# Dilated attention: a second copy of the queries, ordered by residue class, and exponentials written in place

### What does this kernel compute?

```python
DILATED_PATTERNS = ((128, 1), (512, 4), (2048, 16))   # (window, dilation)

def mixer_dilated(q, k, v):
    ...
    for window, dil in DILATED_PATTERNS:
        o, l = dilated_branch(q, k, v, window, dil)   # keys at multiples of dil, within window/2
    ...
    w = jax.nn.softmax(jnp.stack(lses, 0), axis=0)
    o = jnp.sum(w[..., None] * jnp.stack(outs, 0), axis=0)
```

### Which lines change?

`far_q` keeps a head's queries ordered by residue class; ACT writes it from the same PSUM bank as `qT`, for the first request's two turns. Far scores read it instead of every fourth column of `qT`. It has one buffer for all heads, so its writes wait for the last far scores of the head before, and `turns_at` places the three query turns in steps 5 and 6 (before: steps 4 and 5). `prob` is gone: the exponential writes over `s`, which has three buffers instead of two, and the waits follow.

```diff
--- before.py
+++ after.py
@@ -663,7 +663,8 @@
         parts_q = m.sb("parts_q", [P, 2, NT, 2, HD], F32R)
         qT, kT, kL = m.sb("qT", [P, 2, T], F32R), m.sb("kT", [P, 2, KW], F32R), m.sb("kL", [P, 2, KW], F32R)
         v_far, v_sam = m.sb("v_far", [P, NT0, NHA, VW]), m.sb("v_sam", [P, 2, NHA, VW])
-        s, prob, pT = m.sb("s", [P, 2, 2, WIN]), m.sb("prob", [P, 2, 2, WIN]), m.sb("pT", [P, 2, 4, P])
+        far_q = m.sb("far_q", [P, 4, WIN], F32R)
+        s, pT = m.sb("s", [P, 3, 2, WIN]), m.sb("pT", [P, 2, 4, P])
         ob = m.sb("ob", [P, 2, STEPS, 2, BW])
         warm = m.sb("warm", [P, 1])
         sc = [m.ps(f"sc{i}") for i in range(2)]
@@ -695,7 +696,7 @@
 
         def turns_at(i):
 
-            return range((3 * i + 1) // 2, (3 * i + 4) // 2) if i < 6 else ()
+            return {0: range(0, 2), 1: range(2, 3), 2: range(3, 5), 3: range(5, 6), 5: range(6, 8), 6: range(8, 9)}.get(i, ())
 
         def turns_b_at(i):
             return range(i, i + 1) if i < 7 else range(2 * i - 7, 2 * i - 5)
@@ -823,6 +824,11 @@
 
                     act.wait_ge(scores_ready, STEPS * (h - 1))
                 if what == 2:
+                    if t0 < NT0:
+
+                        if h:
+                            act.wait_ge(scores_ready, STEPS * h - 1)
+                        act.copy(far_q[:, :, t0 * P // 4:(t0 + w) * P // 4], gp[n % 2][:, 0:w * P].rearrange("p (m c) -> p c m", c=4))
                     act.copy(qT[:, h % 2, t0 * P:(t0 + w) * P], gp[n % 2][:, 0:w * P]).then_inc(turn_kept, 1)
                     return
                 c = SAMPLE if t0 == NT0 else PAD + t0 * P
@@ -849,11 +855,8 @@
             def exp(n):
                 h, i = divmod(n, STEPS)
                 act.wait_ge(masked, n + 1)
-                if n >= 2:
-
-                    act.wait_ge(tp_ready, n - 1)
                 for x in range(2):
-                    step = act.activation(prob[:, n % 2, x, :], s[:, n % 2, x, :], ACT.Exp, bias=ob[:, h % 2, i, x, HD + 1:BW], scale=-1.0)
+                    step = act.activation(s[:, n % 3, x, :], s[:, n % 3, x, :], ACT.Exp, bias=ob[:, h % 2, i, x, HD + 1:BW], scale=-1.0)
                 step.then_inc(exped, 1)
 
             act.wait_ge(zeros_made, 1)
@@ -900,9 +903,9 @@
 
                     dve.wait_ge(stored[h % 2], 64 * (h // 2))
                 dve.wait_ge(scores_ready, n + 1)
-                if n >= 2:
-
-                    dve.wait_ge(exped, n - 1)
+                if n >= 3:
+
+                    dve.wait_ge(tp_ready, n - 2)
                 for x in range(2):
                     if i == NT0:
                         table = 5 + x
@@ -910,7 +913,7 @@
                         table = 0 if i == 0 else 2 if i == NT0 - 1 else 1
                     else:
                         table = 3 + i // 4
-                    step = dve.tensor_tensor_reduce(s[:, n % 2, x, :], sc[n % 2][:, x * WIN:(x + 1) * WIN], counts[:, table, :], -SCALE, 3e38,
+                    step = dve.tensor_tensor_reduce(s[:, n % 3, x, :], sc[n % 2][:, x * WIN:(x + 1) * WIN], counts[:, table, :], -SCALE, 3e38,
                                                     ALU.add, ALU.min, ob[:, h % 2, i, x, HD + 1:BW])
                 step.then_inc(masked, 1)
 
@@ -984,16 +987,16 @@
                     near_keys = slice(SAMPLE, SAMPLE + WIN) if i == NT0 else slice(i * P, i * P + WIN)
                     hi, lo = kT[:, b, near_keys], kL[:, b, near_keys]
                     if i == NT0:
-                        rows = slice(S0 + x * P, S0 + (x + 1) * P)
+                        rows = qT[:, b, S0 + x * P:S0 + (x + 1) * P]
                     elif x == 0:
-                        rows = slice(i * P, (i + 1) * P)
+                        rows = qT[:, b, i * P:(i + 1) * P]
                     else:
                         g, c = divmod(i, 4)
-                        rows = slice(g * 512 + c, (g + 1) * 512, 4)
+                        rows = far_q[:, c, g * P:(g + 1) * P]
                         hi, lo = far_k[:, b, c, :], far_l[:, b, c, :]
                     out = sc[n % 2][:, x * WIN:(x + 1) * WIN]
-                    pe.matmul(out, qT[:, b, rows], hi, start=True, stop=False)
-                    mm = pe.matmul(out, qT[:, b, rows], lo, start=False, stop=True)
+                    pe.matmul(out, rows, hi, start=True, stop=False)
+                    mm = pe.matmul(out, rows, lo, start=False, stop=True)
                 mm.then_inc(scores_ready, 1)
 
             def p_transposes(n):
@@ -1002,7 +1005,7 @@
 
                     pe.wait_ge(pT_kept, n - 1)
                 for j in range(4):
-                    mm = pe.transpose(tp[n % 2][:, j * P:(j + 1) * P], prob[:, n % 2, j // 2, (j % 2) * P:(j % 2 + 1) * P], ident_f[:])
+                    mm = pe.transpose(tp[n % 2][:, j * P:(j + 1) * P], s[:, n % 3, j // 2, (j % 2) * P:(j % 2 + 1) * P], ident_f[:])
                 mm.then_inc(tp_ready, 1)
 
             def values(n):
```

### What did one profiled run look like?

One profiled execution on the slowest core, in us unless ns is written; L12 is line 12 of the kernel. 1 busy time (PEld: TensorE's weight loads), 2 busy tenths in 40 slices (PEclk: granted clock), 3 DMA queues, 4 the chain that ended last, 5 costly groups with the idle time before them and its releaser, 6 DMA issues. The chain is left out here.

```text
span 1669.0 us, 24914 instructions
## 1 busy us (share of the span) xinstructions
PE 1504.5 (90%) x8102; PEld 1226.6 (73%) x8102; DVE 1182.1 (71%) x1927; ACT 916.6 (55%) x1394; POOL 293.9 (18%) x327
## 2 busy tenths in 40 slices
PE   7499999969999899998999719999999999999964
PEld 1377777759999687776788617888888888888732
DVE  3556576646665687786644377988998998898838
ACT  3221211137776677785422116887888788788721
POOL 2211010121111244443000010111111111110043
PEclk9699999979999999999899859999999999999977
DMA  9534555364545511211322466999999999999665
GB/s 358 199 130 148 165 163 189 114 200 106 138 137 123 183 42 58 84 58 45 116 102 95 155 241 225 385 409 405 407 400 403 408 404 406 399 411 400 257 240 226
DMA packets 172934, 381.14 MB, mean 228 GB/s; under 512 B 34232, under 2 KB 85800, under 8 KB 172852
## 3 DMA queue, kind: packets, MB, share of 16 engines
q1 hardware_dynamic: 160164, 334.43, 55.2%
q0 software_dynamic: 7648, 27.31, 4.4%
q10 hardware_dynamic: 5040, 18.35, 2.8%
HBM read 320.80 MB, written 59.24 MB: 228 GB/s over the span
## 5 line engine op out<-in xcount | busy, mean ns | idle before, releaser
L2160 DVE TENSOR_TENSOR exp_w_lo<-ahead_raw,exp_w_hi 128x1024 fp32r<-128x1024 f32 x376 | 437.9, 1220 | 52.3 <-ACT exp_w_hi L2096 48.0
L2096 ACT CAST exp_w_hi<-ahead_raw 128x1024 fp32r<-128x1024 f32 x376 | 367.8, 1049 | 51.4 <-PEq L1728 29.3
L607 PE MATMUL prj_pp<-in_w_hi,prj_hT_hi 128*128 128x512 f32 (+1 forms) x400 | 151.3, 378 | 2.4 <-DVE prj_hT_lo L488 2.4
L607 PE MATMUL prj_pp<-in_w_lo,prj_hT_hi 128*128 128x512 f32 (+1 forms) x400 | 148.7, 372 | 0.0
L607 PE MATMUL prj_pp<-in_w_hi,prj_hT_lo 128*128 128x512 f32 (+1 forms) x400 | 148.3, 371 | 0.0
L2057 POOL COPY exp_rows<-route_tokens 128x1 int32 (+1 forms) x30 | 34.2, 1140 | 441.9 <-PE exp_txp L2222 441.9
L2238 PE MATMUL exp_pa<-exp_w_hi,exp_xT_hi 128*128 128x512 f32 x256 | 104.5, 408 | 5.0 <-DVE exp_xT_lo L2164 5.0
L913 DVE CUSTOM_DVE_ANT_0 dil_s<-dil_sc,ahead_raw 128x256 f32<-128x256 f32 x144 | 55.4, 422 | 73.0 <-PE dil_sc L996 69.1
L1289 DVE CUSTOM_DVE_ANT_0 gqa_s<-gqa_sc,gqa_zero 128x1024 f32<-128x1024 f32 (+1 forms) x80 | 83.7, 1058 | 31.5 <-PE gqa_sc L1397 25.1
L2238 PE MATMUL exp_pb<-exp_w_hi,exp_xT_hi 128*128 128x512 f32 x256 | 102.2, 399 | 3.8 <-DVE exp_w_lo L2160 3.8
L2238 PE MATMUL exp_pa<-exp_w_hi,exp_xT_lo 128*128 128x512 f32 x256 | 102.1, 399 | 0.0
(11 more groups left out here) (320 smaller groups left out, 3533.3 us busy)
## 6 DMA issues: line engine op xcount, KB each, us to landing
ahead_raw<-in_w SPq DMA_DIRECT2D x376, 512.0 KB, 5.9
prj_ring<-in_w_ada SPq DMA_DIRECT2D x32, 512.0 KB, 4.6
y<-exp_y ACTq DMA_DIRECT2D x32, 512.0 KB, 7.0
mod_ring<-in_w_in SPq DMA_DIRECT2D x16, 576.0 KB, 6.0
mod_ring<-in_w_ada SPq DMA_DIRECT2D x16, 512.0 KB, 7.7
prj_ring<-in_w_adaf SPq DMA_DIRECT2D x16, 512.0 KB, 4.7
y<-ahead_raw SPq DMA_DIRECT2D x5, 1536.0 KB, 7.9
in_x<-in_x_all SPq DMA_DIRECT2D x10, 512.0 KB, 4.2
```

The source lines that it names most:

```text
L607: mm = pe.matmul(pp[PLACE_OF[t, n] % 4][:, 0:hi - lo], a[:, b, k, :], w[:, k, lo:hi], start=(k == 0 and w is w_hi and a is hT_hi), stop=(k ...
L2096: act.copy(w_hi[:, to, :], src).then_inc(hi_done, 1)
L2160: dve.tensor_tensor(w_lo[:, to, :], raw_at(e, c)[0], w_hi[:, to, :].bitcast(F32), ALU.subtract).then_inc(lo_done, 1)
```

### How long did it take before?

| what | value |
|---|---|
| time, median of 3 runs | 1676.95 us (1675.7 to 1677.01) |
| span of the profiled execution | 1669.0 us |
| PE busy | 1504.5 us, 90% |
| DVE busy | 1182.1 us, 71% |
| ACT busy | 916.6 us, 55% |
| POOL busy | 293.9 us, 18% |

### What was expected?

TensorE was taken as the bound of the dilated-attention stage. The sum was 16 - 1 - 2 - 1 = 12 us, so 1676.95 - 12 = 1665 us, range 1660 to 1672.

### Faster or slower?

The kernel now needs 0.71% less time.

The changed kernel takes 1663.94 us (median of 6 runs, 1661.88 to 1668.5) against 1676.33 us of the kernel before on the same chips (1669.84 to 1678.67): a ratio of 0.9929, 95% interval 0.9912 to 0.9947. That is about 12 us less, 9 to 15 by the interval.

What follows compares the result with a forecast made beforehand.

Steps and rivals of the forecast that it cites:

- 16 us from the contiguous loads: Dilated-attention stage, far scores: contiguous `far_q` loads take 0.25 us off each of 64 far steps, 16 us on TensorE.
- 1 us for the first head's copies ahead of any score: Start of the dilated stage: head 0 makes its `far_q` copies on ScalarE before any scores, costing about 1 us.
- 2 us for short waits from the later query turns: Steps 5 and 6: copies and query turns come late, behind step 4's splits; 2 us allowed for short TensorE waits.
- strongest way to the other side: Last query turn's copy a step late: seven heads stall TensorE about 2.4 us each, ending about 1679; slower: chance 0.06.
- 1 us for the load that does not come faster: At the transposes: the wait for the last projections' load, 2.8 us in the profile, doesn't shrink; 1 us allowed.

### Why was the prediction right?

The forecast was 1665 us: 16 us gained by contiguous loads, less 1 for new copies at the start, 2 for new short waits and 1 for a load that does not come faster. Measured were 1663.94, and the main cause is the one it named. **TensorE sets the pace of the dilated stage, and a far score's two weight loads with every fourth query as stationary operand held it for 0.49 us where contiguous ones hold it for 0.25.** With the strided read alone put back into the changed kernel the far pair took 0.49 us again and the kernel 1681.8 us; with the exponentials in place alone put into the kernel before it took 1677.54 us against 1676.74. With the strided read put back the changed kernel takes 1.0026 of the time before, without it 0.9929, so the contiguous read is worth 1.0026 - 0.9929 = about 1%, some 16 us (12 to 21, an estimate from the two intervals), before the copies that feed it are paid.

The Trainium skill bears on the mechanism: its page "Advanced Engine Details and Errata", section "SBUF Cachelines", says that SBUF is read in lines of 16 bytes and that at least two reads must fall on a line to hide the memory's latency. Every fourth fp32 value lies in a line of its own. The trace agrees in kind, 332 ns a strided load against 188 ns (median) a contiguous one; the page gives no price.

The terms of the sum, one by one:

- **16 us from the contiguous loads, 0.25 us off each of 64 far steps.** By the pace of most steps, 64 x (0.49 - 0.25) = 15.4 us. Summed by the starts of the loads, in traces of the two kernels in which no long wait disturbs the stage (a load of the next stage issued one head earlier in both), the far pairs took 31.8 us before and 17.4 after, 14.4 less: the first three far steps of the first head run at a granted clock of 0.50 in both kernels (372 to 376 us) and gain almost nothing. So the term was 1.6 us too large.
- **1 us for the first head's copies ahead of any score.** The first score started at 372.33 us instead of 371.49, 0.84 us later, and 0.25 us later in the pair with the earlier load. Part of it was hidden in the plain pair: before the fifth far step TensorE waited in both kernels for the load of the values (a DMA), 1.27 us before and 0.57 after, and that step's scores started 0.56 us later. So less than the 1 us allowed.
- **2 us for short waits from the later query turns.** In the pair with the earlier load, first to last score took 12.7 us less (163.9 and 151.2 us), 1.7 short of the 14.4. A head took 20.83 us before and 19.29 after, 1.54 less, where 8 x 0.24 = 1.9 was to be had. Here is a head from its first near load to that of the next, first before and then after:

```profile
413.17 0.19 PEld L995 LDWEIGHTS dil_sc<-dil_kT,dil_qT 128*128 128x128 f32 x1
...
434.00 0.19 PEld L995 LDWEIGHTS dil_sc<-dil_kT,dil_qT 128*128 128x128 f32 x1
```

```profile
410.48 0.19 PEld L998 LDWEIGHTS dil_sc<-dil_kT,dil_qT 128*128 128x128 f32 x1 [0.25 <-ACT dil_qT L832]
...
429.77 0.19 PEld L998 LDWEIGHTS dil_sc<-dil_kT,dil_qT 128*128 128x128 f32 x1 [0.26 <-ACT dil_qT L832]
```

  Most of the missing 0.4 is the wait for the last query turn's copy, 0.16 to 0.27 us at each of the seven later heads and 1.7 us in all. It looks like this in the changed kernel:

```profile
449.16 0.42 ACT L832 CAST dil_qT<-dil_gp 128x256 fp32r<-128x256 f32 x1
449.41 0.97 ACT L859 ACTIVATE dil_s<-dil_s,dil_ob 128x256 f32<-128x256 f32 x2
449.63 0.19 PEld L998 LDWEIGHTS dil_sc<-dil_kT,dil_qT 128*128 128x128 f32 x1 [0.27 <-ACT dil_qT L832]
```

  The copy ends at 449.58, the next head's first load starts at 449.63, and the weight loads sat idle for 0.27 us before it. The forecast's strongest way to the other side, a copy a whole step late (2.4 us a head, end at 1679), asked for nine times that.
- **1 us for the load that does not come faster.** This step left out most of what the wait costs, and the runs cannot size the difference that it stands for. In the seventh head ACT waits for the first queries of the next stage, 2.9 us before and 5.8 after (busy us, mean ns, idle before, releaser):

```profile
L812 ACT CAST kv_parts<-ahead_raw 128x512 fp32r<-128x512 f32 x1 | 0.6, 617 | 2.9 <-DMA ahead_raw<-q 2.9
```

```profile
L813 ACT CAST kv_parts<-ahead_raw 128x512 fp32r<-128x512 f32 x1 | 0.6, 617 | 5.8 <-DMA ahead_raw<-q 5.8
```

  TensorE runs dry and afterwards works at half clock for a while, which the forecast left out. The windows around it (stretch, length, then busy us of PE, PEld, DVE, ACT and POOL, granted clock third from the end), of before, of after, and of the kernel before with the exponentials in place alone, each from the idle stretch on:

```profile
515.80:518.50 2.70, 0.00 (x0) 0.00 (x0) 0.00 (x0) 1.40 (x4) 0.71 (x1) 1.00 0.13 37
518.50:523.30 4.80, 4.72 (x28) 4.73 (x29) 2.87 (x11) 2.56 (x8) 0.56 (x1) 0.64 0.00 0
523.30:535.00 11.70, 11.70 (x99) 11.70 (x98) 7.80 (x27) 8.31 (x18) 4.60 (x3) 1.00 0.36 57
```

```profile
505.80:510.20 4.40, 0.10 (x1) 0.00 (x0) 0.78 (x4) 1.39 (x4) 0.70 (x1) 0.77 0.48 159
510.20:518.50 8.30, 8.21 (x38) 7.91 (x39) 3.16 (x10) 4.74 (x12) 0.58 (x1) 0.50 0.08 18
518.50:535.00 16.50, 16.50 (x155) 16.50 (x154) 11.51 (x40) 12.70 (x27) 4.59 (x3) 1.00 0.63 149
```

```profile
516.50:521.80 5.30, 0.21 (x3) 0.06 (x2) 0.78 (x4) 1.54 (x4) 0.97 (x2) 0.73 0.36 117
521.80:543.00 21.20, 21.20 (x105) 21.20 (x105) 8.96 (x28) 10.13 (x22) 4.97 (x4) 0.50 0.22 29
543.00:551.00 8.00, 8.00 (x69) 8.00 (x69) 4.67 (x17) 4.26 (x10) 0.00 (x0) 1.00 1.01 260
```

  TensorE idled for 2.7, 4.4 and 5.3 us and then had about 3.5 (0.36 of 4.8, doubled), 8.3 and 21.2 us at half clock. The third kernel's far steps are those of the kernel before, and this execution was its slowest, 1684.5 us of 1672.74 to 1684.5. The profiled execution of before was a lucky one, which is why the spans differ by 8.8 us and the medians by 12. The timed runs fit this: in 25 runs of the kernel before the mean granted clock fell from 0.948 in the fastest (1670.83 us) to 0.938 in the slowest (1685.05), so executions of one kernel differ in how long they spend at the low clock; these means are over the whole execution and do not say in which stage. With that load issued one head earlier in both kernels the stretch is gone and the times fall to 1667.74 before and 1654.75 after, by about 9 us each in the medians; the intervals leave open whether the wait costs one kernel more. The 1 us was read from one profile's 2.8 us of idle time. It fitted the sum only because, by the medians, nearly the same large cost stands in both kernels, and that was luck. What decides how long the low clock lasts was not tried.

The Trainium skill, "TensorE: Matmul & The Clock Gate", section "HAM oscillation — how this bites in real kernels", tells of waits for DMA that bring TensorE's clock down so that the work after each wait starts cold. The granted clock of 0.50 behind the idle stretch agrees.

So the net is 14.4 - 1.7 = 12.7 us from first to last score in the traces without the long wait, 13.0 us by the medians of that pair, 12.4 us by the medians of the plain pair. The forecast came within about 1 us of the measured time because a gain taken 1.6 us too large met allowances that were about as much too large. The mechanism was right; a match that close is partly luck.

### What carries over to other kernels?

Where TensorE is the bound, compare the starts of consecutive weight loads, not their durations, for each stationary operand: two groups of equal shape that paced differently pointed to the operand's stride here. A second, contiguous copy pays when another engine has room for it, here 16 copies of 0.6 us for 15 us; price also what its later readiness does to the next wait. And this stall cost its idle time plus the low clock that followed it, and the low clock differed between executions, so size such a stall from several executions or by removing it in both kernels.

### What did the runs show of the hardware?

At half clock the strided operand costs almost nothing. In the kernel with the exponentials in place alone, strided, at a granted clock of 0.50 (timeline, weight loads):

```profile
527.57 0.33 PEld L992 LDWEIGHTS dil_sc<-dil_kT,dil_qT 128*128 128x128 f32 x1
527.79 0.33 PEld L993 LDWEIGHTS dil_sc<-dil_kL,dil_qT 128*128 128x128 f32 x1
528.00 0.33 PEld L992 LDWEIGHTS dil_sc<-dil_far_k,dil_qT 128*128 128x128 f32 x1
528.24 0.33 PEld L993 LDWEIGHTS dil_sc<-dil_far_l,dil_qT 128*128 128x128 f32 x1
528.51 0.80 PEld L1002 LDWEIGHTS dil_tp<-ahead_ident,dil_s 128*128 128x128 f32 x4
```

The changed kernel, contiguous, also at 0.50:

```profile
513.66 0.33 PEld L998 LDWEIGHTS dil_sc<-dil_far_k,dil_far_q 128*128 128x128 f32 x1
513.88 0.33 PEld L999 LDWEIGHTS dil_sc<-dil_far_l,dil_far_q 128*128 128x128 f32 x1
514.15 0.80 PEld L1008 LDWEIGHTS dil_tp<-ahead_ident,dil_s 128*128 128x128 f32 x4
```

The strided far pair takes 528.51 - 528.00 = 0.51 us, the contiguous one 514.15 - 513.66 = 0.49. Contiguous loads stretch from 0.19 to 0.33 us when the clock falls, while strided ones take 0.31 and 0.33 us at the full clock and 0.33 at the half. This suggests, but no run here shows, that the strided load is held by the read of the operand and not by TensorE's clock. In the kernel before, an idle stretch of 2.7 us was followed by a granted clock of 0.50, the 1.2 GHz level (520 to 522 us).
